# First products of the next stage issued at a stage's end, and one barrier between stages

**Trace summary.** The page is one execution under the profiler, slowest core; times in us unless marked ns, Lnnn a source line. Parts: engine busy times, 40 slices in busy tenths (PEclk is TensorE's granted clock), DMA queues, the critical chain, the costliest instruction groups (busy, mean ns, idle before and its releaser), DMA issues. The chain is left out here.

```text
span 4197.2 us, 47064 instructions
## 1 busy us (share of the span) xinstructions
PE 3946.5 (94%) x18372; PEld 3139.9 (75%) x18372; DVE 2295.6 (55%) x3158; ACT 1411.8 (34%) x1769; POOL 4.5 (0%) x13
## 2 busy tenths in 40 slices
PE   7999997989999999998798999979999999889998
PEld 6887853987887888784597788743677888777886
DVE  5435666555434444675665434467746773547763
ACT  3322421432322332341232332234333552234541
POOL 0000000000000000000000000000000000000000
PEclk9999998999999999999898999979999999899999
DMA  3222210002223222221001222300222222222222
GB/s 124 91 91 99 87 61 0 1 24 97 92 89 104 95 90 90 98 71 51 1 1 55 94 93 89 105 21 1 74 97 81 100 87 93 92 91 85 95 90 80
DMA packets 51511, 312.55 MB, mean 74 GB/s; under 512 B 6190, under 2 KB 6896, under 8 KB 23348
## 3 DMA queue, kind: packets, MB, share of 16 engines
q1 hardware_dynamic: 51380, 310.77, 21.7%
HBM read 308.65 MB, written 2.10 MB: 74 GB/s over the span
## 5 line engine op out<-in xcount | busy, mean ns | idle before, releaser
L131 PE MATMUL bank<-hidden_hi,w_hi 128*128 128x512 f32 x2688 | 1062.1, 395 | 64.1 <-DVEq L289 50.9
L133 PE MATMUL bank<-hidden_hi,w_lo 128*128 128x512 f32 x2688 | 1054.3, 392 | 0.0
L132 PE MATMUL bank<-hidden_lo,w_hi 128*128 128x512 f32 x2688 | 1054.1, 392 | 0.0
L194 DVE TENSOR_TENSOR w_lo<-w_raw,w_hi 128x2048 fp32r<-128x2048 f32 (+1 forms) x290 | 600.4, 2071 | 397.7 <-ACT w_hi L189 381.1
L189 ACT ACTIVATE w_hi<-w_raw 128x2048 fp32r<-128x2048 f32 (+1 forms) x274 | 471.5, 1721 | 599.7 <-PE bank L133 560.9
L131 PEld LDWEIGHTS bank<-hidden_hi,w_hi 128*128 128x128 f32 x2688 | 510.1, 190 | 181.1 <-DVEq L185 67.6
L132 PEld LDWEIGHTS bank<-hidden_lo,w_hi 128*128 128x128 f32 x2688 | 510.0, 190 | 108.0 <-issue 2.4
L133 PEld LDWEIGHTS bank<-hidden_hi,w_lo 128*128 128x128 f32 x2688 | 509.4, 190 | 107.2
L131 PE MATMUL bank<-ffn_act_hi,w_hi 128*128 128x512 f32 x704 | 273.9, 389 | 0.0
L132 PE MATMUL bank<-ffn_act_lo,w_hi 128*128 128x512 f32 x704 | 273.9, 389 | 0.0
L133 PE MATMUL bank<-ffn_act_hi,w_lo 128*128 128x512 f32 x704 | 273.9, 389 | 0.0
(11 more groups left out here) (416 smaller groups left out, 5538.9 us busy)
## 6 DMA issues: line engine op xcount, KB each, us to landing
w_raw<-in_w_gu SPq DMA_DIRECT2D x132, 1024.0 KB, 4.8
w_raw<-in_w_down SPq DMA_DIRECT2D x96, 704.0 KB, 4.0
w_raw<-in_w_in SPq DMA_DIRECT2D x28, 1024.0 KB, 4.8
w_raw<-in_w_xattn SPq DMA_DIRECT2D x24, 1024.0 KB, 4.8
w_raw<-in_w_out SPq DMA_DIRECT2D x8, 1024.0 KB, 4.8
w_raw<-in_w_xattn_o SPq DMA_DIRECT2D x8, 1024.0 KB, 4.8
hyena_dft<-in_c_dft SPq DMA_DIRECT2D x6, 1024.0 KB, 9.8
w_raw<-in_w_qkv SPq DMA_DIRECT2D x6, 1024.0 KB, 4.8
```

The source lines that it names most:

```text
L131: nc.tensor.matmul(out, w_hi, x_hi, start=start, stop=False)
L132: nc.tensor.matmul(out, w_hi, x_lo, start=False, stop=False)
L133: return nc.tensor.matmul(out, w_lo, x_hi, start=False, stop=stop)
L194: nc.vector.tensor_tensor(self.lo[:, slot, 0:width], self.raw[:, slot, 0:width], self.hi[:, slot, 0:width].bitcast(F32), ALU.subtract)\
```

**Timings so far.**

| | us |
|---|---|
| median of 3 runs | 4195.02 |
| lowest and highest | 4193.18 and 4196.98 |
| the profiled execution | 4198.96 |
| its span | 4197.2 |

**Computes.**

```python
# first block, two layers
x = x + 0.5 * swiglu(rmsnorm(x, ffn1_norm), w_gate, w_up, w_down)        # d_ff 2816
proj = rmsnorm(x, mix_norm) @ w_in
o = concat(gated_delta_net(proj), hyena(proj))
x = x + o @ w_out
x = x + 0.5 * swiglu(rmsnorm(x, ffn2_norm), w_gate, w_up, w_down)
# ... then rmsnorm(x, final_norm); second block, two layers
x = x + axial_gqa_attention(rmsnorm(x))      # layer 0
x = x + multiscale_pool_mixer(rmsnorm(x))    # layer 1
x = x + memory_cross_attention(rmsnorm(x), rmsnorm(mem))
x = x + conv_gated_ffn(rmsnorm(x))
# ... and a last rmsnorm

def rmsnorm(x, gain):
    x32 = x.astype(jnp.float32)
    y = x32 * lax.rsqrt(jnp.mean(x32 * x32, axis=-1, keepdims=True) + EPS)
    return (y * gain.astype(jnp.float32)).astype(x.dtype)
```

**Change tried.** At the end of a stage, TensorE's stream goes on with `then.products(...)`: products of the next stage for the first input tiles (four of eight for both output tiles of slot 0; two of eight for four token tiles in the attention's input; the maps of the first two groups in the pool stage), and then the mean-square product. The next stage starts at the fifth (third) input tile. The sum of squares takes its last tile at the end of the stage before. Output projections use banks 2 to 5, so that banks 0 and 1 are free for the products ahead. The second barrier and the wait for it are left out, except for the hyena, the delta rule and the final norm; a stage's semaphores are handed out again only when the next stage has ended.

```diff
 class Stage:
...
         if exc[0] is None:
...
                     self.nc.sync.sem_clear(range(numbers[first], numbers[i - 1] + 1))
                     first = i
+        Stage.free()
+        Stage.ended.append(self.sems)
+        if self.settle:
             self.nc.all_engine_barrier()
+            Stage.free()
         self.ctx.__exit__(*exc)
...
+AHEAD = 4
+AHEAD_ROWS = 2
...
     def split_dve(self, dve, S):
         dve.wait_ge(S.sem("next_hi"), 1)
         self.nc.vector.tensor_tensor(self.m.w_lo[:, 0, :], self.m.w_raw[:, 0, :], self.m.w_hi[:, 0, :].bitcast(F32),
-                                     ALU.subtract)
+                                     ALU.subtract).then_inc(S.sem("next_split"), 1)
+
+    def products(self, pe, S):
+
+        nc, m = self.nc, self.m
+        pe.wait_ge(S.sem("next_split"), 1)
+        if self.kind == "pairs":
+            for k in range(AHEAD):
+                pe.wait_ge(S.sem("next_h"), k + 1)
+                for j in range(2):
+                    c = slice((j * KD + k) * P, (j * KD + k + 1) * P)
+                    product3(nc, m.bank[j][:, :], m.w_hi[:, 0, c], m.w_lo[:, 0, c], m.h_hi[:, k, :], m.h_lo[:, k, :],
+                             start=(k == 0), stop=False)
+            pe.wait_ge(S.sem("squares"), 1)
+            mean_square(nc, m)
+        elif self.kind == "rows":
+            for k in range(AHEAD_ROWS):
+                pe.wait_ge(S.sem("next_h"), k + 1)
+                for t in range(TT):
+                    tokens, c = slice(t * P, (t + 1) * P), slice(k * T, (k + 1) * T)
+                    product3(nc, m.bank[t][:, :], m.h_hi[:, k, tokens], m.h_lo[:, k, tokens], m.w_hi[:, 0, c],
+                             m.w_lo[:, 0, c], start=(k == 0), stop=False)
+            pe.wait_ge(S.sem("squares"), 1)
+            pe.wait_ge(S.sem("inner_summed"), KD)
+            token_squares_pe(nc, m, m.normed[:, 1, :], TT)
+            token_squares_pe(nc, m, m.ssq, 0)
+        elif self.kind == "pool":
+            for g in range(2):
+                pe.wait_ge(S.sem("next_h"), 2 * g + 2)
+                pool_map_pe(nc, m, g)
+            pe.wait_ge(S.sem("squares"), 1)
+            token_squares_pe(nc, m, m.ssq, 0)
...
-def mean_square_pe(pe, nc, m, S):
-    pe.wait_ge(S.sem("squares"), 1)
-    nc.tensor.matmul(m.bank[7][:, :], m.mean[:, :], m.ssq[:, :], start=True, stop=True)\
-        .then_inc(S.sem("mean_square"), 1)
+def mean_square(nc, m):
+    return nc.tensor.matmul(m.bank[7][:, :], m.mean[:, :], m.ssq[:, :], start=True, stop=True)
...
 def root_act(act, nc, m, S):
-    act.wait_ge(S.sem("mean_square"), 1)
...
 def residual_dve(dve, nc, m, S, steps, d, psum, scale, gain, free=None):
...
     if gain is not None:
         hidden_dve(dve, nc, m, S, d, gain)
+    if d == KD - 1:
+        square_dve(nc, m, steps, d, S.sem("squares"))
...
-        by_turns = first and slot == 0
-        for j, k in [(j, k) for k in range(KD) for j in range(2)] if by_turns else \
+        for j, k in [(j, k) for k in range(AHEAD, KD) for j in range(2)] if first and slot == 0 else \
                 [(j, k) for j in range(2) for k in range(KD)]:
-            if by_turns and (j, k) == (0, 3):
-                mean_square_pe(pe, nc, m, S)
...
 def out_stage(...):
...
             for i in range(turns):
-                pair_pe(pe, nc, m, S, ring, i, 0, lambda k: (m.o_hi[:, k, :], m.o_lo[:, k, :]))
+                pair_pe(pe, nc, m, S, ring, i, 0, lambda k: (m.o_hi[:, k, :], m.o_lo[:, k, :]), bank=OUT_BANK)
+            then.products(pe, S)
...
 def ffn(...):
...
+            for slot in range(2):
+                pe.wait_ge(S.sem(f"banks_free{slot}"), turns + 1)
+            if then is not None:
+                then.products(pe, S)
+            else:
+                pe.wait_ge(S.sem("squares"), 1)
+                mean_square(nc, m)
...
-            squares_dve(dve, nc, m, S, steps)
             ring.split_dve(dve, nc, S, 1, 0)
             inverse_dve(dve, nc, m, S, steps)
...
 def begin(nc, m, io, gain, then):
...
+        @S.block.tensor
+        def _(pe):
+            pe.wait_ge(S.sem("mean_made"), 1)
+            then.products(pe, S)
...
-                if k < KD - 1:
-                    square_dve(nc, m, steps, k)
+                square_dve(nc, m, steps, k, S.sem("squares") if k == KD - 1 else None)
                 hidden_dve(dve, nc, m, S, k, gain)
             then.split_dve(dve, S)
```

More of the change, by code:

```diff
@@ L61, with __init__ @@
 class Stage:
-    def __init__(self, nc, name):
-        self.nc, self.name = nc, name
+    ended = []
+    def __init__(self, nc, name, settle=False):
+        self.nc, self.name, self.settle = nc, name, settle
         self.made = {}
-        self.ctx = ExitStack()
+        self.ctx, self.sems = ExitStack(), ExitStack()
         self.block = nc.Block()
@@ L75, in sem @@
         if what not in self.made:
-            self.made[what] = self.ctx.enter_context(self.nc.semaphore(f"{self.name}_{what}"))
+            self.made[what] = self.sems.enter_context(self.nc.semaphore(f"{self.name}_{what}"))
         return self.made[what]
@@ L90, in __exit__, with free @@
                     first = i
+        Stage.free()
+        Stage.ended.append(self.sems)
+        if self.settle:
             self.nc.all_engine_barrier()
+            Stage.free()
         self.ctx.__exit__(*exc)
+    @staticmethod
+    def free():
+        for sems in Stage.ended:
+            sems.close()
+        Stage.ended.clear()
 class Renamed:
@@ L136, with __init__ @@
 UNIT = 2 * KD * P
+AHEAD = 4
+AHEAD_ROWS = 2
 class Early:
-    def __init__(self, nc, ctx, m, name, src, first, slots=(0, 1)):
-        self.nc, self.m, self.src, self.first, self.slots = nc, m, src, first, slots
+    def __init__(self, nc, ctx, m, name, src, first, slots=(0, 1), kind=None):
+        self.nc, self.m, self.src, self.first, self.slots, self.kind = nc, m, src, first, slots, kind
         self.loaded = [ctx.enter_context(nc.semaphore(f"{name}_early{slot}")) for slot in range(2)]
@@ L266, in residual_dve, with pair_pe @@
         hidden_dve(dve, nc, m, S, d, gain)
-def pair_pe(pe, nc, m, S, ring, i, base, x_tiles, first=False, free="pair_free", after=None):
+    if d == KD - 1:
+        square_dve(nc, m, steps, d, S.sem("squares"))
+def pair_pe(pe, nc, m, S, ring, i, base, x_tiles, first=False, free="pair_free", after=None, bank=0):
     for slot in range(2):
@@ L272, in pair_pe @@
         pe.wait_ge(S.sem(f"{free}{slot}"), i + base + 1)
-        by_turns = first and slot == 0
-        for j, k in [(j, k) for k in range(KD) for j in range(2)] if by_turns else \
+        for j, k in [(j, k) for k in range(AHEAD, KD) for j in range(2)] if first and slot == 0 else \
                 [(j, k) for j in range(2) for k in range(KD)]:
-            if by_turns and (j, k) == (0, 3):
-                mean_square_pe(pe, nc, m, S)
             w_hi, w_lo = ring.tile(slot, j * KD + k)
-            last = product3(nc, m.bank[2 * slot + j][:, :], w_hi, w_lo, *x_tiles(k),
+            last = product3(nc, m.bank[bank + 2 * slot + j][:, :], w_hi, w_lo, *x_tiles(k),
                             start=(k == 0), stop=(k == KD - 1))
@@ L289, in free_banks @@
         dve.sem_inc(S.sem(f"{free}{slot}"), 1)
+OUT_BANK = 2
 def out_stage(nc, m, early, name, w, first, gain, then, renorm=None):
@@ L305, in _ @@
             if renorm is not None:
-                nc.tensor.matmul(m.bank[7][:, :], m.mean[:, :], m.ssq[:, :], start=True, stop=True)\
-                    .then_inc(S.sem("mean_square"), 1)
+                mean_square(nc, m).then_inc(S.sem("mean_square"), 1)
             for i in range(turns):
-                pair_pe(pe, nc, m, S, ring, i, 0, lambda k: (m.o_hi[:, k, :], m.o_lo[:, k, :]))
+                pair_pe(pe, nc, m, S, ring, i, 0, lambda k: (m.o_hi[:, k, :], m.o_lo[:, k, :]), bank=OUT_BANK)
+            then.products(pe, S)
         @S.block.scalar
@@ L314, in _ @@
             if renorm is not None:
+                act.wait_ge(S.sem("mean_square"), 1)
                 root_act(act, nc, m, S)
@@ L341, in _ @@
                         dve.wait_ge(S.sem(f"w_used{slot}" if j else f"tile_done{slot}"), i + 1)
-                        residual_dve(dve, nc, m, S, steps, 4 * i + 2 * slot + j, m.bank[2 * slot + j][:, :], 1.0, gain,
+                        residual_dve(dve, nc, m, S, steps, d, m.bank[OUT_BANK + 2 * slot + j][:, :], 1.0, gain,
                                      S.sem(f"pair_free{slot}") if j else None)
@@ L557, in __call__, with token_squares_pe @@
         return t
-def token_squares_pe(nc, m, ssq, done):
+def token_squares_pe(nc, m, ssq, at):
     for t in range(TT):
-        last = nc.tensor.matmul(m.bank[7][:, t:t + 1], ssq[:, t * P:(t + 1) * P], m.inv_d[:, 0:1],
+        last = nc.tensor.matmul(m.bank[7][:, at + t:at + t + 1], ssq[:, t * P:(t + 1) * P], m.inv_d[:, 0:1],
                                 start=True, stop=True)
-    last.then_inc(done, 1)
+    return last
 def token_root_act(act, nc, m, S):
```

(69 more changed lines are left out.)

12 lines of the change are left out of this document (2 added, 10 removed).

**Forecast.** The prediction took TensorE's idle gaps and slow restarts at stage handovers as the time to win; gains per handover, less 3 us at the first stage, summed to 42.5 us, giving 4153 us, 8 times in 10 between 4138 and 4174.

**Effect.** The kernel needs nearly the same time, 0.33% less.

The changed kernel takes 4183.07 us (median of 12 runs, 4178.22 to 4187.01), the kernel before 4197.15 us (12 runs, 4193.18 to 4199.53). The ratio is 0.9967, with a 95% interval of 0.9958 to 0.9976: 14 us faster, a third of the 42 us that were forecast.

A forecast was written before the change was run, and what follows sets the result against it.

The forecast's parts named there:

- The second barrier: Stage ends elsewhere: dropping second barriers there was to gain 4 us.
- These five handovers: Gains booked: 9 us at two cross-attention inputs, 3 at two convolved feed-forwards, 4 at the pool stage.
- The pool stage: Handover into the pool stage: a gain of 4 us.
- Gaps and slow restarts: Stage handovers: about 4 us gap plus slow-clock products (2.6 us); one barrier idles 0.8 us, too short for the clock to fall.
- The two mixer inputs: Mixer input stages: second slot ends 6 us sooner at each, 12 us for the two.
- the feed-forwards after a projection: Two feed-forwards after an output projection: 5 us gained in all.
- the feed-forward after a feed-forward: One feed-forward following another feed-forward: 4.5 us gained.
- The attention's input: Handover into the attention's input: 4 us gained.
- The later chain at a plain feed-forward: ScalarE and VectorE start 3 us later; TensorE waits about 1.5 us for weights, gaining 2.5 us of 4.
- The start of the program: First stage: loses 3 us, since products wait for the split and its reciprocal comes 6 us later.
- the two cross-attention inputs: Handovers into the two cross-attention inputs: 9 us gained in all.
- The two convolved feed-forwards: Handovers into the two convolved feed-forwards: 3 us gained in all.

**Why the prediction was right about the gaps and wrong about what they were worth.**

**The main cause.** TensorE's gaps between stages were filled as planned, but at five of the twelve handovers (both cross-attention inputs, both convolved feed-forwards, the pool stage) TensorE was not what the next step waited for. There a chain on ScalarE and VectorE decides: the split of the second slot's weights, the square root, a reciprocal of 3.35 us, four refinement operations, then the gate and the convolution or the memory's squares, and the split of the next weights (in the pool stage a short form of it, with the scaling of the rows). Counted from the last product of the stage before, this chain ended at about the same time as before the change or later (0.2 us later at the first convolved feed-forward, 1.6 us later at the first cross-attention input, 0.5 us sooner in the pool stage). The time won ahead of it came back as a wait of 4.1 to 5.6 us, and behind such a wait TensorE ran at half clock.

These five handovers were booked with 16 us of gain and lost 11.7 us, which is 27.7 of the 29 us by which the two traces miss the forecast. A run shows that the chain is the cause: with the four refinement operations left out, the kernel before fell by only 6.6 us (4195.3 to 4188.7), the changed one by 27.8 us (4183.1 to 4155.3). With the same short chain the change is worth 33.4 us in place of 14.1. The pool stage was not touched by that run; with half as many products ahead its wait fell from 5.1 to 1.6 us.

**Gaps and slow restarts, right.** The prediction said that each handover costs about 4 us of gap and some products at 1.2 GHz, and that with one barrier, for which it put 0.8 us without a row to show it, the clock would hold. Measured in the changed kernel: 0.54 us of idling after the barrier at eight handovers, and no slow products behind it. The two mixer inputs won 11.6 us (12 forecast), the feed-forwards after a projection 5.2 us (5), the feed-forward after a feed-forward 4.8 us (4.5). The attention's input won 7.4 us, more than the 4 booked. Two things the prediction read too simply: of the twelve waits that it summed to 69.8 us four stood at output projections, which got no products ahead, and the rest of the two mixers, for which it had no term, gave 7.1 us back.

**The later chain at a plain feed-forward, right.** A plain feed-forward is one without the convolution. Forecast: reciprocal 11.3 us after the last product and a wait of about 1.5 us for the next weights. Measured: 11.2 us, and 1.31 us in the line below, from the changed kernel's TensorE timeline (1014.65 - 989.51 = 25.1 us after the last product):

```profile
1014.65 0.50 PE L145 MATMUL bank<-hidden_hi,w_hi 128*128 128x512 f32 x1 [1.31 <-DVE w_lo L244]
```

**The start of the program, right in sign.** A loss of 3 us was forecast and 4.2 us measured to the end of the first feed-forward: the products had to wait for the first split, at 26.2 us.

**The step that failed: the sum applied the gain of TensorE's side where the chain decided.** The chain was followed only for the plain feed-forward. Nine microseconds were booked for the two cross-attention inputs; they lost 3.8. There the memory's squares stand on VectorE behind the reciprocal, and TensorE must have their sum before it goes on. The first row is from the kernel before, the others from the changed one:

```profile
3043.91 1.05 PE L564 MATMUL bank<-inv_d,xproj_mssq 128*128 128x1 f32 x8 [1.16 <-DVE xproj_mssq L1014]
...
3023.79 1.86 PE L615 MATMUL bank<-inv_d,xproj_mssq 128*128 128x1 f32 x8 [5.64 <-DVE xproj_mssq L1053]
3025.51 0.77 PE L145 MATMUL bank<-hidden_hi,w_hi 128*128 128x512 f32 x1
3026.09 0.63 PE L146 MATMUL bank<-hidden_lo,w_hi 128*128 128x512 f32 x1
```

This wait had been 1.16 us, and the product that it ends came 27.7 us after the last product of the stage before; now it comes 29.3 us after it, because VectorE's reciprocal starts 11.2 us after that product where it had started 9.6 us after it. Behind it thirteen products run at the lower clock, where it had been eight. At the second of these inputs the sum came 1.4 us sooner, and that was lost again at the lower clock; there the products ahead had themselves waited 3.95 us for the split of their weights. The two convolved feed-forwards were booked with 3 us of gain and lost 4.3: the convolution makes their chain longer, and in the first of them the restart on the next weights moved from 27.8 to 28.0 us after the last product. That a wait inside a stage would bring the lower clock back was in no term.

**The pool stage, booked with 4 us of gain, lost 3.6.** Its first windowed products wait for ScalarE, which scales its rows after the root, and that chain ended 0.5 us sooner only (12.1 instead of 12.6 us after the last product of the stage before). TensorE, with its maps made ahead, waited 5.14 us and then ran the 40 products at half clock, 8.89 us where it was 4.85 us. The kernel before, then the changed one:

```profile
3584.10 4.85 PE L1233 MATMUL bank<-pool_band,pool_rows 128*128 128x120 f32 x40 [0.66 <-ACT pool_rows L1255]
...
3565.49 8.89 PE L1275 MATMUL bank<-pool_band,pool_rows 128*128 128x120 f32 x40 [5.14 <-ACT pool_rows L1295]
```

The row of that stretch has the granted clock behind the engines' busy times, 0.50:

```profile
3565.50:3574.00 8.50, 8.50 (x40) 8.50 (x41) 0.75 (x1) 1.40 (x4) 0.00 (x0) 0.50 0.67 265
```

**More products ahead than the chain allows make it worse.** The one barrier waits for the products ahead, so VectorE and ScalarE wait for them too. The numbers here are of the first convolved feed-forward. With two input tiles ahead in place of four, VectorE's first split came 7.5 instead of 9.0 us after the last product, the wait of 4.14 us shrank to 1.47 us, the granted clock behind it stayed at 1.00, and the kernel took 4162.5 us, 20 us less than with four (its four executions lie between 4152.0 and 4174.7 us, so the 20 is rough). With none ahead it took 4215.6 us. The prediction did not ask whether fewer products would gain more.

**The second barrier, undervalued.** It was booked with 4 us for the stages where nothing else changed; apart from the mixers these won 7.2 us. With it put back everywhere the changed kernel took 4193.2 us, 10 us more: TensorE's twelve waits at stage starts grew by 0.5 us each on average.

**On the clock.** In every stretch read here the granted clock was 1.00 or 0.50 of full speed, or a mean of the two. By the Trainium skill, page "TensorE: Matmul & The Clock Gate", section "What's actually happening", the array's clock has two levels, 1.2 and 2.4 GHz, set by how busy it has been. The traces agree: products come 0.43 us apart behind a wait of 4.14 us and 0.227 us apart behind one of 1.3 to 1.5 us. The Trainium skill, page "Perfetto Trace Analysis", section "Optimization Strategy", advises to find the gaps of the limiting engine and what it waits for, and then to make those dependencies start sooner or end faster. The change did neither for VectorE's chain, it gave TensorE other work meanwhile; the run with the four refinement operations left out made the chain 2.6 us shorter and took 27.8 us less, which agrees.

**What stays open.** Behind its input (the first two slots) the first mixer was 4.0 us longer than before and the second 3.2 us. In the rest of the input projection it is 0.5 and 2.1 us, with waits of 0.2 to 1.0 us for the split of the next weights that were not there before; in the hyena, whose TensorE work the change does not touch, 2.3 and 1.1 us; the delta rules are within 0.4 us of their length before. Why the hyena takes longer was not settled, nor was it tried to do the memory's squares at another place.

**What to carry to other kernels.**

Before work is moved ahead on the engine that looks like the limit, follow for each kind of stage the chain on the other engines from the same starting point to the next thing that this engine needs; the move gains at most the slack between the two, and a gap that it makes behind it can cost the clock as well. Work put ahead of a barrier delays every engine behind that barrier, so its amount is a size to be tuned (here two tiles beat four by about 20 us and none by about 53 us), not something to be maximised.

**What the runs showed of the hardware.**

For the split of the next weights, waits of 1.31 to 1.52 us brought no slow products; one of 4.14 us was followed by about 12 of them (12 at 0.43 in place of 0.227 us are about 2.4 us lost) and one of 4.13 us by eight. At the sum of the memory's squares, a wait of 5.64 us was followed by 12 or 13, but one of 1.16 us in the kernel before by eight as well, so the wait's length alone does not decide; that wait is followed directly by eight products of one column each, and no run tells what the wait and what these do to the clock. Nor do the slow products begin at the same place. With half of the products ahead TensorE waited 2.92 us for this sum in both cross-attention inputs, in the same code. The first time the clock fell only after five products at full speed, the second time at once:

```profile
3020.90 1.05 PE L615 MATMUL bank<-inv_d,xproj_mssq 128*128 128x1 f32 x8 [2.92 <-DVE xproj_mssq L1053]
3021.81 0.48 PE L145 MATMUL bank<-hidden_hi,w_hi 128*128 128x512 f32 x1
3022.13 0.40 PE L146 MATMUL bank<-hidden_lo,w_hi 128*128 128x512 f32 x1
...
3023.05 0.59 PE L147 MATMUL bank<-hidden_hi,w_lo 128*128 128x512 f32 x1
3023.44 0.63 PE L145 MATMUL bank<-hidden_hi,w_hi 128*128 128x512 f32 x1
...
3619.43 1.05 PE L615 MATMUL bank<-inv_d,xproj_mssq 128*128 128x1 f32 x8 [2.92 <-DVE xproj_mssq L1053]
3620.34 0.72 PE L145 MATMUL bank<-hidden_hi,w_hi 128*128 128x512 f32 x1
3620.86 0.63 PE L146 MATMUL bank<-hidden_lo,w_hi 128*128 128x512 f32 x1
```

With a single barrier TensorE idled 0.54 us at a handover, and a second barrier added 0.5 us on average.
